# Attention as one sequence of 64 units, with the next pair's projections between them

### Which function is being tuned?

```python
h = rms_norm(x, g_mix); proj = h @ w_in          # q, k, v (512 each), u (512)
z = q @ k.T / sqrt(64)                           # per head, 128 query rows at a time
tail = reversed cumulative sum of log_sigmoid(-z) over the causal keys behind s
weights = where(causal, exp(log_sigmoid(z) + tail), 0); attn = weights @ v
pooled = trailing mean of u over 2, 4, 8, 16 positions, minus u; pool_out = (pooled @ pool_w) * pool_scale
x = x + concat(attn, pool_out) @ w_out
x = x + moe(rms_norm(x, g_moe)); out = rms_norm(x, g_final)
```

### What does the change do?

The four pairs of 16 units become one sequence of 64 units without a hardware loop. Inside a pair the row blocks come in the order 4, 3, 5, 2, 6, 1, 7, 0. The projections of the next pair are cut into 96 single matmuls, 8 after the scores of each of the pair's first 12 units, in a PSUM bank of their own (`pj`); q, k and v have two sets of buffers. Scores go through three banks of 512 columns instead of two buffers of 1024. The `beta` buffers go from four to three. The first copy of the summation (`half_copy`) and the store of a unit's result (`take`) move from VectorE to ScalarE, and a part of the weight splits from GpSimd to VectorE. To make room in SBUF, the pooling result goes to memory after the first stage and is read back at the start of the output projection, ahead of the output weights.

```diff
+    pool_mem = nc.dram_tensor("pool_mem", [P, KO // 2, T], F32, kind="Internal").ap()
...
@@ project, sync
+                for g in range(NW):
+                    sp.wait_ge(act_read, at[("mix", 2 * g + 1)] + 1)
+                    sp.dma_start(pool_mem[:, g, :], pool_T[:, g, :]).then_inc(pool_out, 16)
+                sp.wait_ge(pool_out, 16 * NW)
@@ attend
+    PER_PAIR = 2 * TT
+    ORDER = [4, 3, 5, 2, 6, 1, 7, 0]
+    units = [(hp, i, h) for hp in range(PAIRS) for i in ORDER for h in range(2)]
...
+    WT, BETA, SCORES, AHEAD = 4, 3, 3, 2
+    PROJ = 4
+    STEPS = 3 * KO
+    PER_UNIT = 8
...
@@ attend, scalar
+                def sigmoids(n):
+                    w = (units[n][1] + 1) * P
+                    if n >= 2:
+                        act.wait_ge(weight_ok, n - 1)
+                    if n >= BETA:
+                        act.wait_ge(tp_full, groups_to[n - BETA])
+                    for q in pieces_of(n):
+                        _, a, b = pieces[q]
+                        act.wait_ge(sc_full, q + 1)
+                        nc.scalar.activation(stay[n % 2][:, T - w + a:T - w + b], sc[q % SCORES][:, 0:b - a], ACT.Sigmoid, scale=-1.0)
+                        nc.scalar.activation(beta[n % BETA][:, a:b], sc[q % SCORES][:, 0:b - a], ACT.Sigmoid).then_inc(sc_free, 1)
...
+                for n in range(N):
+                    hp, p = divmod(n, PER_PAIR)
+                    if hp + 1 < PAIRS:
+                        if 0 < p <= PROJ_UNITS and p % UNITS_PER_PART == 0:
+                            qk_high(PROJ * (hp + 1) + p // UNITS_PER_PART - 1)
+                        if p == 5:
+                            v_high(hp + 1)
+                    if hp + 2 < PAIRS and p in SPLIT_AT:
+                        split(hp + 2, *SPLIT_AT[p])
+                    if n >= 2:
+                        half_copy(n - 2)
+                    if n >= 3:
+                        take(n - 3)
+                    copies(n)
+                    if n + AHEAD < N:
+                        sigmoids(n + AHEAD)
@@ attend, vector
+                for n in range(N):
+                    hp, p = divmod(n, PER_PAIR)
+                    weights(n)
+                    if n >= 1:
+                        lows(n - 1)
+                    if n >= 2:
+                        sum_parts(n - 2)
+                    if hp + 1 < PAIRS:
+                        if 0 < p <= PROJ_UNITS and p % UNITS_PER_PART == 0:
+                            qk_low(PROJ * (hp + 1) + p // UNITS_PER_PART - 1)
+                        if p == 5:
+                            v_low(hp + 1)
@@ attend, tensor
+                for n in range(N):
+                    hp, p = divmod(n, PER_PAIR)
+                    if n + AHEAD < N:
+                        scores(n + AHEAD)
+                    if hp + 1 < PAIRS and p < PROJ_UNITS:
+                        r, s = divmod(PER_UNIT * p, STEPS)
+                        projection(PROJ * (hp + 1) + r, range(s, s + PER_UNIT))
+                    transposes(n)
+                    if n >= 2:
+                        fold_values(n - 2)
+                    if n:
+                        values(n - 1)
@@ project_out, sync
+                for a in range(0, T, HALF):
+                    sp.dma_start(pool_T[:, :, a:a + HALF], pool_mem[:, :, a:a + HALF]).then_inc(pool_in, 16)
@@ project_out, scalar, mixed_high
+                    if t % (TT // 2) == 0:
+                        act.wait_ge(pool_in, 32)
```

More of the change, by code:

```diff
@@ L86, in hybrid_moe_kernel @@
                 v_all = at.enter_context(nc.sbuf_tensor("v_all", [P, TT, QKV], F32))
-                project(nc, k, x_tiles, g_mix, w_in, pool_w, pool_scale, h_hi, h_lo, v_all, pool_T, attn)
+                with nc.sbuf_tensor("pool_T", [P, KO // 2, T], F32) as pool_T:
+                    project(nc, k, x_tiles, g_mix, w_in, pool_w, pool_scale, h_hi, h_lo, v_all, pool_T, attn, pool_mem)
                 attend(nc, k, w_in, h_hi, h_lo, v_all, attn)
             k["x2"] = keep.enter_context(nc.sbuf_tensor("x2", [P, TT, D], F32, side="right"))
-            project_out(nc, k, x_tiles, g_moe, w_out, w_router, b_router, attn, pool_T, h_rows)
+            project_out(nc, k, x_tiles, g_moe, w_out, w_router, b_router, attn, pool_mem, h_rows)
         with ExitStack() as moe:
             part = lambda n, s, d=F32: moe.enter_context(nc.sbuf_tensor(n, s, d))
+            k["bias_gu"] = part("bias_gu", [P, 2 * D // P, E_])
             k["bias_dn"] = part("bias_dn", [E_, D])
@@ L336, in attend @@
 def attend(nc, k, w_in, h_hi, h_lo, v_all, attn):
[L339 to L351, removed]
+    PER_PAIR = 2 * TT
+    ORDER = [4, 3, 5, 2, 6, 1, 7, 0]
+    units = [(hp, i, h) for hp in range(PAIRS) for i in ORDER for h in range(2)]
+    N = len(units)
+    pieces = [(n, a, min(a + HALF, (i + 1) * P)) for n, (_, i, _) in enumerate(units) for a in range(0, (i + 1) * P, HALF)]
+    pieces_to = [sum(1 for m, _, _ in pieces if m <= n) for n in range(N)]
+    groups = [(n, kb) for n, (_, i, _) in enumerate(units) for kb in range(0, i + 1, 4)]
+    groups_to = [sum(1 for m, _ in groups if m <= n) for n in range(N)]
+    pieces_of = lambda n: [q for q, (m, _, _) in enumerate(pieces) if m == n]
+    groups_of = lambda n: [q for q, (m, _) in enumerate(groups) if m == n]
+    WT, BETA, SCORES, AHEAD = 4, 3, 3, 2
+    PROJ = 4
+    STEPS = 3 * KO
+    PER_UNIT = 8
+    UNITS_PER_PART = STEPS // PER_UNIT
+    PROJ_UNITS = PROJ * UNITS_PER_PART
+    assert PER_UNIT * UNITS_PER_PART == STEPS and PROJ_UNITS <= PER_PAIR - AHEAD
+    SPLIT_AT = {7: (0, 0), 9: (0, 1), 13: (1, 0), 15: (1, 1)}
+    half_k = lambda i, f: (slice(None), i, slice(f * KO // 2, (f + 1) * KO // 2))
     with ExitStack() as c:
@@ L357, in attend @@
         wq_hi, wq_lo = sb("wq_hi", [P, 2, KO, P], F32R), sb("wq_lo", [P, 2, KO, P], F32R)
-        q_hi, q_lo, k_hi, k_lo = (sb(n, [P, T], F32R) for n in ("q_hi", "q_lo", "k_hi", "k_lo"))
-        v_pair = sb("v_pair", [P, TT, 2, 2, HD], F32R)
+        qk_hi, qk_lo = ([[sb(f"{'qk'[i]}_{part}{s}", [P, T], F32R) for i in range(2)] for s in range(2)] for part in ("hi", "lo"))
+        v_pair = [sb(f"v_pair{s}", [P, TT, 2, 2, HD], F32R) for s in range(2)]
         beta = [sb(f"beta{i}", [P, T]) for i in range(BETA)]
@@ L383, in _ @@
             def _(sp):
-                def load(hp):
+                for hp in range(PAIRS):
                     for i in range(2):
[L386 to L391, removed]
+                        if hp:
+                            sp.wait_ge(wq_lo_ok[i], 2 * hp)
+                        sp.dma_start(w_qk[:, i], w_in[0, :, i * QKV + hp * P:i * QKV + (hp + 1) * P]
+                                     .rearrange("(k p) n -> p k n", p=P)).then_inc(w_qk_in[i], 16)
@@ L411, in _ @@
[L411 to L419, removed]
-                                         ACT.Copy).then_inc(v_hi_ok, 1)
[L422 to L455, removed]
@@ L457, in _, with split @@
-                with act.Fori(0, PAIRS - 1) as hp:
-                    body(hp, False)
-                body(PAIRS - 1, True)
+                def split(hp, i, f):
+                    if f == 0:
+                        act.wait_ge(w_qk_in[i], 16 * hp + 16)
+                        if hp:
+                            act.wait_ge(pj_full, PROJ * (hp - 1) + 2 * i + 2)
+                    part = half_k(i, f)
+                    nc.scalar.activation(wq_hi[part], w_qk[part], ACT.Copy).then_inc(wq_hi_ok[i], 1)
@@ new lines, in qk_high, with v_high @@
+                def qk_high(r):
+                    hp, i, half = r // PROJ, r % PROJ // 2, r % 2
+                    act.wait_ge(pj_full, r + 1)
+                    nc.scalar.activation(qk_hi[hp % 2][i][:, half * HALF:(half + 1) * HALF], pj_bank(r)[:], ACT.Copy,
+                                         scale=HD ** -0.5 if i == 0 else 1.0).then_inc(qk_hi_ok, 1)
+                def v_high(hp):
+                    if hp >= 2:
+                        act.wait_ge(av_group, groups_to[PER_PAIR * (hp - 1) - 1])
+                    nc.scalar.activation(v_pair[hp % 2][:, :, :, 0, :],
+                                         v_all[:, :, hp * P:(hp + 1) * P].rearrange("p t (h d) -> p t h d", h=2),
+                                         ACT.Copy).then_inc(v_hi_ok, 1)
@@ new lines, in copies @@
+                def copies(n):
+                    for q in groups_of(n):
+                        nk = min(4, units[n][1] + 1 - groups[q][1])
+                        act.wait_ge(tp_full, q + 1)
+                        if q >= WT:
+                            act.wait_ge(av_group, q - WT + 1)
+                        nc.scalar.activation(wT[q % WT][:, 0:nk, 0, :], tp[q % 2][:, 0:nk * P].rearrange("p (b t) -> p b t", t=P),
+                                             ACT.Copy).then_inc(wt_hi_ok, 1)
@@ new lines, in half_copy, with take @@
+                def half_copy(n):
+                    act.wait_ge(av_group, groups_to[n])
+                    if n >= 2:
```

(184 more changed lines are left out.)

151 lines of the change are left out of this document (14 added, 137 removed).

### What did one profiled run look like?

How to read it: one execution, slowest core, us unless ns; L and a number is a source line. 1 busy time by engine, 2 the same in 40 slices (tenths; PEclk the granted TensorE clock), 3 DMA queues, 4 the chain that set the end, 5 groups by cost and what they waited for, 6 DMA issues and landing times. The chain is left out here.

```text
span 2341.8 us, 41760 instructions
## 1 busy us (share of the span) xinstructions
PE 2207.5 (94%) x14022; PEld 1907.5 (81%) x14023; DVE 1719.5 (73%) x2055; ACT 1394.1 (60%) x1840; POOL 692.8 (30%) x599
## 2 busy tenths in 40 slices
PE   7979999979689999999999999999999999999993
PEld 5757778758548899898998888999898998888992
DVE  4228667754457799887997778899887998777892
ACT  5124443331136687686876666887686776666862
POOL 0011211100013344343443333453343533333430
PEclk9977687689769999999999999999999999999997
DMA  4010000040268799988997778999898998777964
GB/s 139 10 36 19 18 0 0 1 164 37 99 217 272 237 303 315 284 264 263 305 307 237 239 249 278 277 326 304 279 276 265 309 297 276 239 246 244 287 218 165
DMA packets 371789, 486.15 MB, mean 208 GB/s; under 512 B 12192, under 2 KB 287136, under 8 KB 371712
## 3 DMA queue, kind: packets, MB, share of 16 engines
q1 hardware_dynamic: 358112, 438.75, 57.7%
q0 software_dynamic: 13632, 46.80, 7.7%
HBM read 450.65 MB, written 34.87 MB: 207 GB/s over the span
## 5 line engine op out<-in xcount | busy, mean ns | idle before, releaser
L1434 PE MATMUL mm<-x_s,w_hi 128*128 128x320 f32 (+1 forms) x4096 | 1023.7, 343 | 13.6 <-DVE pieces L1336 8.8
L1436 PE MATMUL mm<-x_s,w_lo 128*128 128x160 f32 (+1 forms) x4096 | 941.3, 230 | 0.0
L1434 PEld LDWEIGHTS mm<-x_s,w_hi 128*128 128x128 f32 x4096 | 772.6, 189 | 24.3 <-DVE pieces L1336 11.3
L1436 PEld LDWEIGHTS mm<-x_s,w_lo 128*128 128x128 f32 x4096 | 785.3, 192 | 1.2
L1294 DVE TENSOR_TENSOR w_lo<-raw,w_hi 128x2048 fp32r<-128x2048 f32 x192 | 439.6, 2289 | 120.6 <-ACT w_hi L1207 109.0
L1294 DVE TENSOR_TENSOR w_lo<-x,w_hi 128x2048 fp32r<-128x2048 f32 x192 | 439.1, 2294 | 119.9 <-ACT w_hi L1207 112.7
L1207 ACT ACTIVATE w_hi<-x 128x2048 fp32r<-128x2048 f32 x192 | 365.9, 1916 | 136.6 <-PE mm L1461 126.8
L1207 ACT ACTIVATE w_hi<-raw 128x2048 fp32r<-128x2048 f32 x192 | 367.2, 1913 | 7.9 <-PEq L871 7.5
L1172 POOL TENSOR_TENSOR pieces<-pieces 128x320 f32<-128x320 f32 x128 | 286.1, 2235 | 182.7 <-ACT pieces L1262 182.7
L1146 POOL DMA_INDIRECT acc_rows<-x,idx_cur x64 | 109.9, 1718 | 657.0 <-ACT x L1238 647.3
L1227 ACT ACTIVATE half<-mm,b_gu 128x160 f32<-128x160 f32 x512 | 185.5, 385 | 128.7 <-PE mm L1436 128.7
(11 more groups left out here) (233 smaller groups left out, 3218.5 us busy)
## 6 DMA issues: line engine op xcount, KB each, us to landing
raw<-in_w_gate_up SPq DMA_DIRECT2D x160, 1024.0 KB, 6.0
x<-in_w_gate_up SPq DMA_DIRECT2D x96, 1024.0 KB, 7.2
x<-in_w_down SPq DMA_DIRECT2D x96, 1024.0 KB, 5.8
raw<-in_w_down SPq DMA_DIRECT2D x32, 1024.0 KB, 5.0
h_rows<-H SPq DMA_DIRECT2D x9, 512.0 KB, 2.6
acc_rows<-x POOLq DMA_DIRECT2D x9, 512.0 KB, 2.9
X<-in_x SPq DMA_DIRECT2D x8, 512.0 KB, 7.0
w_qk<-in_w_in SPq DMA_DIRECT2D x8, 512.0 KB, 4.8
```

Of the source, the lines that this page charges most:

```text
L1434: nc.tensor.matmul(dst[:, :, 0:width], hi_[:, ko, m * P:(m + 1) * P], x_s[:, ko, :, 0:width], start=ko == 0, stop=False)
L1436: ins = nc.tensor.matmul(dst[:, 0, 0:width], lo_[:, ko, m * P:(m + 1) * P], x_s[:, ko, 0, 0:width], start=False, stop=ko == KO - 1)
```

### How long did it take before?

| | us |
|---|---|
| time, median of 3 runs | 2344.69 (2340.6 to 2346.76) |
| the profiled execution's own time | 2343.53 |
| its span in the profile | 2341.8 |
| PE busy (TensorE matmul) | 2207.5 (94%) |
| DVE busy (VectorE) | 1719.5 (73%) |
| ACT busy (ScalarE) | 1394.1 (60%) |
| POOL busy (GpSimd) | 692.8 (30%) |

### What was expected?

Attention was taken as bound in turn by half-clock TensorE and by stretches leaving VectorE idle. Overlap saves 3 x 17 + 5 = 56 us; the round trip costs 7 and about 3, net about 46: 2298 us, range 2268 to 2334.

### What happened to the run time?

New time over old: 0.9969, so close to no change.

The changed kernel takes 2337.8 us (median of 7 runs, 2331.72 to 2340.49) where the old one takes 2344.69 us. The ratio is 0.9969, with a 95% interval of 0.9955 to 0.9983: faster, but by a seventh of what was forecast. The profiled execution has a span of 2336.5 us.

The account below looks back on a forecast made before the run.

Parts of the forecast that it names:

- What bounded the old attention: Attention, about 327 us: TensorE at half clock bounds wide row blocks; narrow blocks and 22 us of projections leave VectorE idle or waiting.
- a pair of 85 us falls to 66 to 70 us: First three pairs of attention: spreading projection matmuls over 12 of 16 units overlaps both engines, saving 3 x 17 us.
- TensorE's 56 us: TensorE's work per pair in attention: 22 us of projections plus about 34 us for the units at full clock, an estimate.
- ScalarE's share: ScalarE's work per pair in attention: rises from 36 to about 44 us by taking over copies from VectorE.
- 66 us for the last pair: Last pair of attention, without a projection behind it: falls from 71 to 66 us, 5 us of the saving.
- VectorE's relief: Attention: VectorE loses each sum's first half and the result's store, 4.5 and 3.4 us a pair, leaving about 51 us.
- The round trip of the pooled half: Pooling result through memory: 2 MB read ahead of the output weights costs 7 us, waiting for the last store about 3.
- the last store: Pooled half's write to memory: waiting for it adds about 3 us.
- The danger named: Attention: gaps keep TensorE at half clock during projections, pairs about 108 us, kernel about 2420 us; slower by over 0.3%: chance 0.07.

### Why was the prediction wrong?

The forecast was 2298 us with a range of 2268 to 2334 us; the kernel took 2337.8 us. The direction held, the size did not.

**What bounded the old attention: half right.** The forecast read that TensorE runs at half clock in the wide row blocks and VectorE idles during the projections. That was so, and both became less: in the first three pairs the granted clock rose from 0.73 to between 0.84 and 0.89 (full speed, 2.4 GHz, most of the time, where the wide row blocks had run at 1.2 GHz), and TensorE's busy time fell from 81 to about 70 us, VectorE's from 59 to 54. But the forecast took the time of the busier engine, with 10 to 14 us added for imperfect overlap, as the length of a pair.

**The step that failed: a pair of 85 us falls to 66 to 70 us, because two engines with 56 and 51 us of work now run at once.** It fell to 80 to 82 us, with TensorE busy 68 to 71 and VectorE 53 to 55 of them. Attention gained 9.6 us instead of 56. Two things in this step were wrong. TensorE's 56 us were too few: 34 of them were an estimate for the 16 units at full clock, but in the last pair with the row blocks in the order 0 to 7, without projections and at a granted clock of 0.93, the units kept TensorE busy for 47.3 us. And how well the engines overlap isn't a fixed allowance: it hung on the place of the projection matmuls. (ScalarE's share was forecast at 44 us a pair and was 37 to 39.)

**The main cause is where the projection matmuls stand in TensorE's queue.** Eight of the next pair's 96 projection matmuls come after a unit's scores and before the transposes of a unit whose weights may be ready. ScalarE's copies wait for these transposes, its next sigmoids stand behind the copies, and the scan after the next waits for these, so the eight matmuls can lengthen the step of every unit that has them; at a new quarter of the projection TensorE also waits for the only projection bank with the transposes behind it (17.5 us in 9 waits), and in one place transposes that were ready started 5.5 us late. With only these matmuls moved behind the values product, the kernel took 2302.5 us instead of 2337.8, the pairs 69 to 73 us: 35.3 of the roughly 40 us that the forecast missed, and inside its range. The work and the order of the row blocks were the same. In the first pair the clock was too (0.88 against 0.89), and it fell from 80.2 to 72.8 us; in the others the clock rose as well, from 0.84 and 0.86 to 0.92 and 0.93, and in the last pair, which has no projections, from 0.59 to 0.71. So the place of the matmuls is shown as the cause, while in these pairs the part of the shorter chain and that of the clock aren't separated. Nor is it known what the wait for the bank costs by itself: with VectorE emptying the bank ahead of a unit's scan the kernel took 2334.6 us, but that only halved TensorE's wait (to 9.6 us) and made VectorE wait 43.4 us for ScalarE's high part. The Trainium skill's page "TensorE: Matmul & The Clock Gate", section "Step-by-step: what each phase is for", says that matmuls stay in program order and only weight loads are pulled ahead. The trace agrees: the transposes that were ready at 209.8 us ran at 215.3 us, only after the eighth projection matmul.

**A second cause is the mixed order of the row blocks.** The forecast said nothing of it and expected 66 us for the last pair, which has no projections; it took 70.3. The old kernel's last pair, from its first scan to the end of attention, had taken 66.4 us already, so the 5 us that the forecast counted here, from 71 to 66, came from where its row was cut. With the order 0 to 7 alone, the kernel took 2314.7 us, 23.1 us less: 3 us less in each pair with projections and 13 in the last, whose granted clock was 0.93 instead of 0.59. With both changes it took 2284.6 us. The last pair's loss goes with the clock: in the mixed order TensorE was busy for all of the 40 us from 407 to 447 us at a granted clock of 0.50, while in the order 0 to 7 the clock was 1.00 for most of the pair and VectorE, busy for 9.9 of 10 us there, was the limit. Why the order of the row blocks changes the clock isn't shown, nor is it shown where the 3 us of each earlier pair come from; the first of them fell from 80.2 to 77.0 us at nearly the same clock (0.87 against 0.89).

**VectorE's relief was counted as gain, and was none.** The forecast took 8 us a pair off VectorE, by moving the first copy of each sum and the store of the result to ScalarE. With these copies back on VectorE the kernel took 2341.0 us, about 3 us more in all and hardly outside the spread of the runs: VectorE's amount of work wasn't what a unit waited for.

**The round trip of the pooled half: right in kind, too large.** The forecast charged 7 us for reading 2 MB ahead of the output weights and 3 us for the last store. ScalarE did wait for the read, 8.9 us, but the whole stretch from the output projection's first transpose to the routing grew by only 4.9 us; its later waits for the output weights were shorter (4.5 us in all against 7.3). No run takes the round trip out alone. The store delayed attention's first instruction by 3.1 us (125.0 to 128.1 us), but the first weight splits, now on two engines, gave that back: the first projection matmul starts at 134.6 us instead of 134.1, and the first scan at 164.1 instead of 163.7. So of the 9.6 us by which attention ended earlier about 5 remained.

**The danger named was not what happened.** The forecast's strongest way to a slower kernel was a clock that stays at half while the projections run, with about 108 us a pair. With the projections between the units the mean clock of a pair was 0.84 to 0.89, and the second pair, with 0.84, took hardly longer than the first with 0.89 (81.6 against 80.2 us); so the clock didn't stay at half, and no pair came near 108 us.

The Trainium skill's page "Perfetto Trace Analysis", section "Optimization Strategy", says that where the most-contended engine changes over time, performance may be improved by interleaving those regimes. The runs agree, and the gain hung on the place: with the projections between scores and transposes the end of attention moved from 487.3 to 477.7 us, 9.6 us earlier, and with them behind the values product to 443.2 us, 44.1 us earlier. Both numbers hold the other parts of the change too.

### What carries over to other kernels?

When filler work (work for other units, put in to fill an engine's idle time) goes into an in-order queue, its amount is not the only question; ask which instruction stands behind it, and whether another engine is waiting for that one. Put it behind the last instruction that others wait for, where the engine would stand idle: eight matmuls in each of 36 units, 0.23 us each at full clock, moved by a few places were worth 35 us. And when no engine is near full (here 70 and 54 us of 81), forecast the length of one step of the chain by following it through the timeline, not by the larger sum of busy times.

### What did the runs show of the hardware that was not expected?

- In the last pair, which has the same 16 units without projections in all these kernels, the busier TensorE had the lower clock: with the order 0 to 7 the granted clock was 0.93 with TensorE busy 47.3 of 57.3 us, with the mixed order 0.59 with TensorE busy 63.1 of 70.3 us. For 40 us of the mixed order's last pair TensorE was busy all the time at 0.50, the lower clock of 1.2 GHz: a large busy share was here a sign of the lower clock, at which the same work takes longer. What made the clock fall isn't shown.
- With the later pairs' projections left out, the clock of the units was between 0.57 and 0.65. Each of the first three pairs took 65 to 68 us, only 1 to 8 us less than with the projections behind the values product (69 to 73 us, at 0.88 to 0.93), though it had 22 us less of TensorE work. The last pair, with the same work in both, took 68.4 us at 0.65 against 65.3 us at 0.71.
